# Casting weight loads of the first phase in halves of 512 columns, with a signal for each half

### What is the reference?

```python
h = _rmsnorm(x, norm_g) * (1.0 + scale[:, None, :]) + shift[:, None, :]
p = h @ w_in                       # w_in: 1024 x 8224, float32
(q, k, v, z_gla, ra_f, ra_b, u, vs, z_gmlp, m_gla, m_gmlp) = _split_cols(p, IN_SPLITS)
...
u = jax.nn.gelu(u, approximate=False)
vs = _layernorm(jax.nn.gelu(vs, approximate=False), gmlp_ln_g, gmlp_ln_b)
...
y_gmlp = (u * sg * jax.nn.silu(z_gmlp)) @ w_br_gmlp
```

### What does the change do?

Each of the four weights that were loaded whole is loaded by two issues of 512 columns, each with a semaphore of its own; Wqk was loaded so already. In the first step a projection waits for the first half before its first 512 columns and for the second half before the rest. The order of the loads, their bytes and the arithmetic stay.

```diff
-            for w, c0, s in ((Wvs, C_VS, ld_wvs), (Wu, C_U, ld_wu), (Wv, C_V, ld_wv), (Wzm, C_ZM, ld_wzm),
-                             (Wqk, C_Q, ld_wqk)):
+            for w, c0, halves in ((Wvs, C_VS, (ld_wvs, ld_wvs2)), (Wu, C_U, (ld_wu, ld_wu2)), (Wv, C_V, (ld_wv, ld_wv2)),
+                                  (Wzm, C_ZM, (ld_wzm, ld_wzm2)), (Wqk, C_Q, (ld_wqk, ld_wk))):
                 if w is Wqk:
                     e.wait_ge(wa_mm, 8)
-                    for n in range(2):
-                        e.dma_start(out=w[:, :, H[n]], in_=w_in_v[:, :, c0 + n * 512:c0 + (n + 1) * 512]
-                                    ).then_inc((s, ld_wk)[n], 16)
-                else:
-                    e.dma_start(out=w[:], in_=w_in_v[:, :, c0:c0 + 1024]).then_inc(s, 16)
+                for n in range(2):
+                    e.dma_start(out=w[:, :, H[n]], in_=w_in_v[:, :, c0 + n * 512:c0 + (n + 1) * 512]
+                                ).then_inc(halves[n], 16)
...
-            def tm(pr, W, h, k):
+            def tm(pr, W, h, k, second=None):
+
                 for n in range(2):
+                    if n == 1 and second is not None:
+                        e.wait_ge(second, 16)
                     for kc in range(8):
...
-                    tm(b, Wvs, h, 0).then_inc(p_vs, 1)
+                    tm(b, Wvs, h, 0, ld_wvs2 if s == 0 else None).then_inc(p_vs, 1)
...
                     fm(d, Wu, h, 0).then_inc(p_u, 1)
+                    if s == 0:
+                        e.wait_ge(ld_wu2, 16)
                     e.wait_ge(a_ex, 2 * s + 2)
                     fm(a, Wu, h, 512).then_inc(p_u, 1)
...
-                    tm(c, Wv, h, 0).then_inc(p_v, 1)
+                    tm(c, Wv, h, 0, ld_wv2 if s == 0 else None).then_inc(p_v, 1)
...
                     if s + 1 < NST:
                         trans_h(s + 1)
+                    if s == 0:
+                        e.wait_ge(ld_wzm2, 16)
                     e.wait_ge(a_u, 2 * s + 2)
                     fm(a, Wzm, h, 512).then_inc(p_zm, 1)
```

More of the change, by code:

```diff
@@ L122, in build_program @@
         scT = sb(top, "scT", [128, 8, NSEQ], F32)
-        (ld_c, ld_a4, ld_id, ld_wra, ld_wvs, ld_wu, ld_wv, ld_wzm, ld_wqk, ld_wk, ld_sc, sc_rdy, wa_mm, m_row, m_t, m_tr, b_rs,
-         b_in, b_wsb, b_bb, m_alpha, m_msk) = sems("", "ld_c ld_a4 ld_id ld_wra ld_wvs ld_wu ld_wv ld_wzm ld_wqk ld_wk ld_sc sc_rdy "
+        (ld_c, ld_a4, ld_id, ld_wra, ld_wvs, ld_wu, ld_wv, ld_wzm, ld_wqk, ld_wvs2, ld_wu2, ld_wv2, ld_wzm2, ld_wk, ld_sc, sc_rdy, wa_mm, m_row, m_t, m_tr, b_rs,
+         b_in, b_wsb, b_bb, m_alpha, m_msk) = sems("", "ld_c ld_a4 ld_id ld_wra ld_wvs ld_wu ld_wv ld_wzm ld_wqk ld_wvs2 ld_wu2 ld_wv2 ld_wzm2 ld_wk ld_sc sc_rdy "
                                                   "wa_mm m_row m_t m_tr b_rs b_in b_wsb b_bb m_alpha m_msk")
```

### What did one profiled run look like?

How to read it: one execution, slowest core, us unless ns; L and a number is a source line. 1 busy time by engine, 2 the same in 40 slices (tenths; PEclk the granted TensorE clock), 3 DMA queues, 4 the chain that set the end, 5 groups by cost and what they waited for, 6 DMA issues and landing times.

```text
span 1546.6 us, 29843 instructions; the slowest of 8 cores (1542.7 to 1546.6 us)
## 1 busy us (share of the span) xinstructions
PE 1448.6 (94%) x11387; PEld 1070.5 (69%) x11468; DVE 948.8 (61%) x1392; ACT 822.1 (53%) x1205; POOL 32.6 (2%) x63
## 2 busy tenths in 40 slices
PE   5649999999999999999889999999999999999996
PEld 0327777777777677777577777877778877788774
DVE  1136898898988788887634465444554445544454
ACT  1145676777777677766434544445444454444541
POOL 1100000000000000000000000000000000000000
PEclk9789999999999999999999999999999999999998
DMA  9994556555555432217962333223342233322211
GB/s 268 185 169 104 150 146 177 164 148 152 166 170 151 130 117 110 110 69 227 323 200 81 112 137 121 99 83 103 136 139 94 86 106 137 137 83 87 99 56 55
DMA packets 63853, 208.16 MB, mean 135 GB/s; under 512 B 10134, under 2 KB 12182, under 8 KB 57822
## 3 DMA queue, kind: packets, MB, share of 16 engines
q1 hardware_dynamic: 48304, 184.77, 34.9%
q0 software_dynamic: 15408, 21.47, 10.0%
HBM read 158.99 MB, written 79.18 MB: 154 GB/s over the span
## 4 chain that ended last, share of the span: by engine, by line
PE 61%; DVE 19%; issue 7%; DMA 5%; ACT 5%; another core or an unknown queue 1%; DVEq 1%; ACTq 0%; POOL 0%; SPq 0%; POOLq 0%
PE ps L663 29%; PE ps L656 14%; PE ps L530 10%; PE ps L523 3%; DVE G L1179 3%; DMA W<-w_in 3%; DVE hT L1163 2%; DVE T L1086 2%; DMA W<-w_ada 2%; DVE qk L1103 2%; DVE Cb L1113 1%; DVE Cf L1113 1%; DVE tmm L1313 1%; DMA s_sb<-Sb 1%
## 5 line engine op out<-in xcount | busy, mean ns | idle before, releaser
L530 PE MATMUL ps<-hT,W 128*128 128x256 bf16 x3072 | 349.8, 273 | 15.3 <-DMA W<-w_in 9.3
L530 PEld LDWEIGHTS ps<-hT,W 128*128 128x128 bf16 x3072 | 298.9, 98 | 64.0 <-issue 22.5
L523 PE MATMUL ps<-W,hT 128*128 128x512 bf16 x976 | 225.0, 384 | 25.2 <-DMA W<-w_in 21.1
L663 PE MATMUL ps<-hT,W 128*128 128x256 bf16 x2048 | 230.3, 273 | 2.0 <-DVE wsT L1305 1.7
L663 PEld LDWEIGHTS ps<-hT,W 128*128 128x128 bf16 x2048 | 200.3, 98 | 29.3 <-issue 3.2
L523 PEld LDWEIGHTS ps<-W,hT 128*128 128x128 bf16 x1024 | 99.2, 99 | 136.7 <-issue 32.6
L1349 DVE SCALAR_TENSOR_TENSOR qk<-qk,ps 128x1024 f32<-128x1024 f32 x32 | 39.1, 1221 | 246.9 <-PE ps L663 246.9
L656 PE MATMUL ps<-W,vb 128*128 128x512 bf16 x496 | 113.8, 383 | 9.2 <-DVE T L1282 5.9
L656 PE MATMUL ps<-W,hT 128*128 128x512 bf16 x495 | 113.9, 383 | 7.7 <-DVE tmm L1313 6.4
L663 PE MATMUL ps<-Cf,W 128*128 128x256 bf16 x1024 | 114.4, 273 | 0.0
L663 PEld LDWEIGHTS ps<-Cf,W 128*128 128x128 bf16 x1024 | 100.2, 98 | 11.6
(11 more groups left out here) (168 smaller groups left out, 2234.7 us busy)
## 6 DMA issues: line engine op xcount, KB each, us to landing
xt<-x SPq DMA_DIRECT2D x32, 512.0 KB, 5.8
s_qk<-qk SPq DMA_DIRECT2D x16, 1024.0 KB, 4.9
xt<-s_qk SPq DMA_DIRECT2D x16, 1024.0 KB, 5.7
W<-s_wst SPq DMA_DIRECT2D x6, 2048.0 KB, 14.9
W<-w_ada SPq DMA_DIRECT2D x8, 1024.0 KB, 16.9
W<-w_in POOLq DMA_DIRECT2D x4, 2048.0 KB, 49.2
s_hts<-hT SPq DMA_DIRECT2D x16, 512.0 KB, 3.1
s_v<-vb SPq DMA_DIRECT2D x16, 512.0 KB, 2.6
```

Of the source, the lines that this page charges most:

```text
L523: ins = e.matmul(P[pr][:, H[n]], lhsT=h[:, kc, k * 128:(k + 1) * 128], rhs=W[:, kc, H[n]], start=(kc == 0), stop=(kc == 7))
L530: ins = e.matmul(P[pr][:, m * ST:(m + 1) * ST], lhsT=W[:, kc, c0 + m * 128:c0 + (m + 1) * 128], rhs=h[:, kc, :], start=(kc == 0), stop=(kc ...
L663: ins = e.matmul(P[pr][:, m * ST:(m + 1) * ST], lhsT=W[:, kc, c0 + m * 128:c0 + (m + 1) * 128], rhs=h[:, kc, :], start=(kc == 0), stop=(kc ...
```

### How fast was the old version?

| | before |
|---|---|
| time, median of 3 runs | 1548.87 us (1547.79 to 1551.06) |
| profiled execution, time | 1548.11 us |
| profiled execution, span of the slowest core | 1546.6 us |
| TensorE matmul busy | 1448.6 us (94%) |
| VectorE busy | 948.8 us (61%) |
| ScalarE busy | 822.1 us (53%) |
| GpSimd busy | 32.6 us (2%) |
| chain that ended last: TensorE / VectorE / DMA | 61% / 19% / 5% |
| in it: DMA W<-w_in | 3% |

### What was expected?

The prediction took the casting queue to bound the first step and TensorE the later ones; at most 1.5 us won against 1.4 us for shorter rows left 0.5 us or less off: 1548.3 us, 8 in 10 between 1544.5 and 1552.3.

### Did it help?

The edit cost 0.52% of the run time.

The changed kernel takes 1559.64 us in the median of 7 runs, beside 1550.24 us for the kernel before in as many; the ratio is 1.0052, with a 95% interval of 1.0037 to 1.0067. It is slower, by about 8 us (6 to 10 by that interval).

A forecast was written before the change was run, and what follows sets the result against it.

The forecast's parts named there:

- That the casting queue sets the first step, and that later steps only shift: First 136 us: the casting queue's order and rate set the step's end; every later step is bound by TensorE.
- What short rows cost: Loading of four weights, 13 us each: twice the rows, at most some 8% slower; a third of it taken, 1.4 us.
- The way that it could end slower: The 8% holds in full, 4 us over 52 us of loading; Wqk lands later: 1551.5 us; slower by over 0.2%: 0.20.
- What the early release gives: First step: half a Wzm projection, 3.66 to 5.47 us, leaves the path, but only about 1.5 us can be won.
- the 6.5 reckoned: Loads of the four weights: the first half of a weight lands about 6.5 us earlier.
- That q would bind again: After Wzm: Wqk's first half lands about 122.6 us, TensorE reached q at about 124.1, so the queue binds after 1.5 us.
- The clock after the new gaps: First step: a slow granted clock after the new gaps (0.76 at 108 to 114.4 us) eats part of the 1.5 us.

The follow-up runs named there:

- Quarters: Against the kernel before, the four weights loaded in quarters of 256 columns, four issues each, TensorE waiting for all four: 1564.75 us, ratio 1.0085 (1.0050 to 1.0121).

### Why was the prediction wrong?

The main cause of the measured 8 us (ratio 1.0052; medians 1550.24 and 1559.64 us) is the halved length of the rows that the casting loads move. With the halves' loads alone, and TensorE waiting for whole weights as before, the kernel took 1563.13 us, 0.76% over the kernel before (0.23 to 1.28%); with as many issues but rows of the full 1024 columns it took 1552.73 us, a ratio of 0.9997 (0.9961 to 1.0032). The two differ only in the rows, and the first reaches its fourth weight, Wzm, 9.3 us later after the first issue (81.3 us against 72.0, means over eight cores).

Point by point:

- **That the casting queue sets the first step, and that later steps only shift: right.** TensorE's idle time in the first step rose from 23.7 to 28.0 us (means over eight cores), the second step took 39.8 us before and after, and the second step's start moved by 8.2 us (134.7 to 142.9), beside 8 us measured. Of these, 6.2 us lie between the first cast's issue and the second step (93.1 to 99.2 us). The other 2.0 us lie ahead of the issue (41.7 to 43.7 us), where the programs do the same; kernels that differ only in the loads showed 42.3 to 43.0 us there, so it is not put down to the change.
- **What short rows cost: this step failed.** The prediction took the rate of Wqk, whose rows are 512 columns long already, beside that of a stretch that it called Wzm's, found "at most some 8%", counted a third of it over 52 us, and had 1.4 us. Measured were 9.3 us. The comparison was of short rows with short rows. In that stretch of the kernel before (core 2, 108 to 114.4 us) the queue was moving Wqk already, and most packets were its rows (packets, MB, GB/s, and packets by size):

```profile
DMA packets 842, 0.94 MB, mean 147 GB/s; under 512 B 16, under 2 KB 755, under 8 KB 841
```

That is 739 rows of 512 columns (1,024 bytes written, four fifths of the bytes) and 86 of 1024. So the 8% bounded nothing. Told apart by size, from v to Wzm in the same trace, a row of 512 columns took 8.12 us per MB for each engine and one of 1024 took 6.86 (means over eight cores), 18% more. Two smaller errors came on top: the queue worked 72 us from the issue to Wzm and not four times 13, and a third of the bound was taken with no row that asked for it.

- **The wait: the prediction had no term for engines that run apart.** It reckoned with one landing time for a load. The trace shows sixteen increments of each load's semaphore, and TensorE waits for the last. Before, those of Wzm came 57.0 to 71.3 us after the first issue; in the changed kernel those of its second half came 56.9 to 82.5 us after it (means over eight cores). The first was no later and the last 11.2 us later. In the two kernels that wait for whole weights, half rows put the mean increment of Wzm back by 6.7 us (60.1 to 66.8) and the last by 9.3 (71.7 to 81.0); so about 2.6 of the 9.3 us are a wider spread.
- **The way that it could end slower was the right one, at less than half its size.** It was given as 8% in full, 4 us, and 1551.5 us. The mechanism came, at 14% over the whole stretch.
- **What the early release gives: right in kind, under-sized.** It was put at 1.5 us at most, bound by Wqk's own arrival. With the release the second step begins 99.2 us after the issue, and without it 102.9: 3.7 us, about one half projection. There was more room than reckoned, because short rows brought Wzm nearer to q: q's first half landed 8.0 us after Wzm before (71.3 and 79.3 us from the issue), and 5.5 us after it with half rows and whole waits (81.0 and 86.5). The first half of Wzm did land 6.2 us ahead of the second, near the 6.5 reckoned, but at 76.3 us from the issue, 5.0 later than the whole of Wzm before. That q would bind again was right: TensorE waits 0.83 to 1.45 us for it on seven of the eight cores.
- **The clock after the new gaps: right, and small.** TensorE worked 51.1 us in the first step with the release and 49.9 without it, on the same matmuls: 1.2 us, at a granted clock of 0.50 to 0.55 in the stretches where halves of v and Wzm ran after a wait. That is near the lower of its two levels, 1.2 GHz.

The sum then is 9.5 us lost on the way to the second step by short rows (102.9 against 93.4 us from the issue) and 3.7 us given back, 5.8 us, beside 6.2 us in the two traces of before and after.

Why a short row costs more for its bytes is not settled, nor why the price is highest up to Wvs (29%, then 11 to 17%), nor whether the shorter read or the shorter write makes it, since every edit here shortened both. It is neither the number of issues nor GpSimd's issuing time, which ended before Wqk's issue was released, nor more bytes on the other queue. It is not a fixed time for each row either: a row of 1024, 512 and 256 columns took 221, 130 and 75 ns, where a fixed part that fits the first two would make the third 85. Quarters have three times as many extra rows as halves and cost 15.0 instead of 9.3 us up to Wzm, and 13 instead of 12 in the whole time, a difference within the noise. And why the engines run further apart with short rows is open: Wqk's first half, whose rows and issue are the same in all kernels, landed over 13.2 us behind full rows and over 19.6 us behind half rows.

The Trainium skill says in "DMA: Bandwidth & Descriptors", section "Why a DMA increments its semaphore by 16 and not by 1", that the engines of one load finish independently and that only the full count means that all data has landed. The trace agrees: the sixteen increments of Wzm's load before the change are 14.3 us apart.

The Trainium skill gives a price on the same page, "DMA: Bandwidth & Descriptors", in "Why small descriptors are slow (HBM only)": about three cycles of overhead for a packet beside one for each 32 bytes. By that, an estimate, a source row of 2 KB instead of 4 KB (64 + 3 cycles twice against 128 + 3) would cost about 2%. The runs here showed 14% more time per MB, and the measurement decides.

### What carries over to other kernels?

When a stretch is bound by a casting load, the price of splitting it lies in the length of the rows and not in the number of issues: two issues of full 1024-column rows cost nothing that could be measured (ratio 0.9997, 0.9961 to 1.0032), two of 512-column rows 0.76%, for a release that gave back 3.7 us. A split that keeps the rows and releases the consumer early was not run. Before splitting, ask what comes next in the same queue: here the release gave back 3.7 us, about one half projection, and TensorE then waited again, for q. Before taking a rate from a stretch, see from its packets' sizes what it moves; here the stretch before Wzm's matmuls was four fifths Wqk. And a consumer waits for the last of a load's sixteen increments; for the halves of Wzm it came 26 to 27 us after the first.

### What did the runs show of the hardware?

- Casting loads with rows of 512 columns (2 KB of float32 read, 1 KB of bf16 written) took 14% more DMA time per MB than rows of 1024 columns over the same stretch (8.04 against 7.07 us per MB for each engine), and rows of 256 columns 28% more (9.02), Wqk's rows of 512 columns counted in all three. By packets of one size, rows of 512 columns took 8.74, 7.78, 7.66 and 7.26 us per MB in the four parts of the stretch, and rows of 1024 took 6.77, 7.03, 6.55 and 6.34.
- The sixteen semaphore increments of one casting load of 2 MB (bf16) were 14.3 us apart before the change (Wzm), and those of each of its halves of 512 columns 27.4 and 25.6 us after it (means over eight cores).
- GpSimd's issue of a casting load took 0.88 us with 1024 rows of 1024 columns and as much with rows of 512 or 256 (3.51 us for four, 7.00 for eight, 13.12 for fifteen): the length of the rows does not change it. With 512 rows of 1024 columns eight issues took 5.95 us, 0.74 us each. After fifteen issues of 1024 rows, and those of the setup ahead of them, the next one came only 12.91 to 18.71 us later on the eight cores; what held it, the profile does not show.
